# Weight splits in halves beside attention, and memory attention by pairs of tiles, in a hybrid attention and expert block

**Trace summary.** How to read it: one execution, slowest core, us unless ns; L and a number is a source line. 1 busy time by engine, 2 the same in 40 slices (tenths; PEclk the granted TensorE clock), 3 DMA queues, 4 the chain that set the end, 5 groups by cost and what they waited for, 6 DMA issues and landing times.

```text
span 1064.3 us, 12462 instructions
## 1 busy us (share of the span) xinstructions
PE 966.9 (91%) x5027; PEld 593.1 (56%) x5027; DVE 432.3 (41%) x763; ACT 315.1 (30%) x589; POOL 38.0 (4%) x30
## 2 busy tenths in 40 slices
PE   5999899997999999999998299999998989899884
PEld 4889677775777888888876133333333333333222
DVE  3632466678773233334522603232332232323224
ACT  4723456655664232334332001010100000100004
POOL 0190000000000000000000000000000000000000
PEclk9999999999999999999999599999999999989998
DMA  9432121112200723232296899999999999999993
GB/s 296 144 107 71 43 78 26 43 57 80 80 2 1 198 81 119 79 107 91 79 403 291 337 379 427 427 427 426 428 427 429 429 427 430 426 429 427 429 424 127
DMA packets 55896, 258.93 MB, mean 243 GB/s; under 512 B 4365, under 2 KB 33450, under 8 KB 43050
## 3 DMA queue, kind: packets, MB, share of 16 engines
q1 hardware_dynamic: 54410, 253.56, 60.3%
q0 software_dynamic: 1152, 4.19, 1.0%
q10 hardware_dynamic: 288, 0.53, 0.2%
HBM read 254.08 MB, written 4.19 MB: 243 GB/s over the span
## 4 chain that ended last, share of the span: by engine, by line
PE 71%; DMA 17%; DVE 6%; ACT 3%; issue 2%; SPq 1%; ACTq 0%; DVEq 0%; POOLq 0%
PE bank L1337 13%; DMA gu_w<-in_w_up 12%; PE bank L1054 11%; PE bank L1056 11%; PE bank L1055 11%; PE bank L1372 8%; DMA down_w<-in_w_down 2%; PE bank L1097 2%; PE bank L1131 2%; PE bank L1088 2%; PE bank L1316 2%; PE bank L1184 1%; PE bank L1185 1%; PE bank L1186 1%; PE bank L1068 1%
## 5 line engine op out<-in xcount | busy, mean ns | idle before, releaser
L1337 PE MATMUL bank<-gu_w,xs_t 128*64 128x512 f32 x1024 | 236.0, 608 | 11.6 <-DMA gu_w<-in_w_gate 10.5
L1337 PEld LDWEIGHTS bank<-gu_w,xs_t 128*64 128x64 f32 x1024 | 71.5, 139 | 159.0 <-issue 139.2
L1434 DVE TENSOR_TENSOR w_lo<-w_raw,w_hi 128x512 fp32r<-128x512 f32 (+4 forms) x77 | 98.3, 1279 | 124.6 <-ACT w_hi L802 124.6
L1054 PE MATMUL bank<-nt_hi,w_hi 128*128 128x512 f32 x336 | 134.9, 401 | 3.7 <-DVE w_lo L1434 3.4
L1056 PE MATMUL bank<-nt_hi,w_lo 128*128 128x512 f32 x336 | 131.3, 391 | 0.0
L1055 PE MATMUL bank<-nt_lo,w_hi 128*128 128x512 f32 x336 | 131.2, 390 | 0.0
L1372 PE MATMUL bank<-down_w,hidden_t 128*64 128x512 f32 x464 | 107.0, 612 | 8.4 <-ACT hidden_t L999 5.9
L1698 DVE TENSOR_TENSOR h_tok<-bank,h_tok 128x512 f32<-128x512 f32 x120 | 74.4, 683 | 25.7 <-PE bank L1316 25.7
L802 ACT ACTIVATE w_hi<-w_raw 128x512 fp32r<-128x512 f32 (+4 forms) x77 | 81.8, 1065 | 9.3 <-PE bank L1186 6.4
L1054 PEld LDWEIGHTS bank<-nt_hi,w_hi 128*128 128x128 f32 x336 | 63.3, 188 | 23.1 <-issue 9.5
L1372 PEld LDWEIGHTS bank<-down_w,hidden_t 128*64 128x64 f32 x464 | 33.1, 140 | 72.2 <-issue 63.5
(11 more groups left out here) (269 smaller groups left out, 1349.9 us busy)
## 6 DMA issues: line engine op xcount, KB each, us to landing
gu_w<-in_w_up SPq DMA_DIRECT2D x32, 2048.0 KB, 30.0
gu_w<-in_w_gate SPq DMA_DIRECT2D x31, 2048.0 KB, 28.7
down_w<-in_w_down SPq DMA_DIRECT2D x29, 2048.0 KB, 21.4
w_raw<-in_w_in SPq DMA_DIRECT2D x22, 1024.0 KB, 5.0
w_raw<-in_w_mem_kv SPq DMA_DIRECT2D x4, 1024.0 KB, 9.2
w_raw<-in_w_out SPq DMA_DIRECT2D x4, 1024.0 KB, 5.0
last_down<-in_w_down_last SPq DMA_DIRECT2D x4, 1024.0 KB, 22.5
x_tok<-in_x SPq DMA_DIRECT2D x4, 512.0 KB, 11.3
```

Source lines behind the costliest of these rows:

```text
L1054: pe.matmul(ps, l_hi, r_hi, start=(k == 0), stop=False)
L1337: last = pe.matmul(bank[m][CAP * hf:CAP * hf + CAP, :], xs_t[:, 4 * c + k, rows], gu_w[i][2 * m + c][:, k, HALF * hf:HALF * hf + HALF], st ...
L1434: dve.tensor_tensor(w_lo[j % 2][:, part], w_raw[j % 2][:, part], w_hi[j % 2][:, part].bitcast(F32), ALU.subtract).then_inc(w_lo_ready, end ...
```

**Timings so far.**

- time, median of 3 runs: 1069.94 us (1068.33 to 1070.56)
- the profiled execution's own time: 1066.1 us
- its span: 1064.3 us
- TensorE busy (PE): 966.9 us, 91%
- VectorE busy (DVE): 432.3 us, 41%
- ScalarE busy (ACT): 315.1 us, 30%
- HBM read: 254.08 MB, 243 GB/s over the span

**Task.**

```python
n = rmsnorm(h, g_mix)                       # 512 tokens x 1024
z = n @ w_in
q_na, k_na, v_na, c_q, c_kv, k_rope, q_mem, gate_logits = split(z)
y_na  = neighbourhood_attention(q_na, k_na, v_na, na_rpb)      # 8 heads of 64
y_mla = latent_attention(c_q, c_kv, k_rope, ..., w_uq, w_ukv)  # 8 heads of 64 + 32
y_mem = memory_attention(q_mem, mem, g_mem, w_mem_kv)          # 4 heads of 128, 256 memory tokens
gates = sigmoid(gate_logits)
merged = gates[0] * (y_na @ w_o_na) + gates[1] * (y_mla @ w_o_mla) + gates[2] * (y_mem @ w_o_mem)
h = x + merged @ w_out
h = h + expert_choice_ffn(rmsnorm(h, g_ffn), ...)   # 16 experts, 64 tokens each, SwiGLU
out = rmsnorm(h, g_final)
```

**Patch.** Beside attention, the split of a weight tile is put into the list of steps as two halves (1024 of 2048 elements each in a full job) in place of four quarters. The memory branch's units go in pairs, as those of the other branches do: at the even unit TensorE makes the scores of both tiles and VectorE takes the greatest of both; at the odd unit VectorE normalises both. For the neighbourhood and latent branches the new conditions say the same as the old ones. In the closing normalisation, the second half's split result (ye2_lo) now comes after two of the four gain products instead of after all four.

```diff
@@ plan
-                    queued = [("split", st[1] + 2, q, q + 1) for q in range(QUARTERS)]
+                    queued = [("split", st[1] + 2, q, q + 2) for q in range(0, QUARTERS, 2)]
@@ tensor engine, at a unit
                         if UNITS[u][0] == "mla":
-                            if UNITS[u][3] == 0:
+                            if u % 2 == 0:
                                 mla_scores(u)
-                        elif UNITS[u][0] != "na":
-                            scores(u)
-                        elif UNITS[u][3] == 0:
+                        elif u % 2 == 0:
 
                             scores(u)
                             scores(u + 1)
@@ vector engine, at a unit
-                        if UNITS[u][0] == "mem":
-                            greatest(u)
-                        elif UNITS[u][3] == 0:
+                        if u % 2 == 0:
                             greatest(u)
                             greatest(u + 1)
-                    if u is not None and UNITS[u][0] != "mem":
-                        if UNITS[u][3] == 1:
+                        else:
                             normalise(u - 1)
                             normalise(u)
-                    elif unit_at(st, NORM_LAG) is not None and UNITS[unit_at(st, NORM_LAG)][0] == "mem":
-                        normalise(unit_at(st, NORM_LAG))
@@ vector engine, the end
-            for t in range(TB):
+            for t in range(2):
                 gain_first_half(t)
             dve.wait_ge(y_hi_ready, N_EXP + 1)
             dve.scalar_tensor_tensor(ye2_lo[:], bank[5][:], slot_gain[:, N_EXP - 1:N_EXP], ye2_hi[:].bitcast(F32),
                                      ALU.mult, ALU.subtract).then_inc(y_ready, 1)
+            for t in range(2, TB):
+                gain_first_half(t)
```

**Outcome.** The edit hardly moved the run time (-0.38%).

The changed kernel takes 1064.56 us (median of 6 runs, 1063.41 to 1065.87), the kernel before 1068.0 us beside it (6 runs). The ratio is 0.9962, with a 95% interval of 0.9947 to 0.9977: about 4.1 us less (2.5 to 5.7 us going by the interval and the median of before, 1068.0); the two medians themselves differ by 3.4 us.

The account below looks back on a forecast made before the run. Up to the experts TensorE was taken as the chain. First two holes 3.4, third hole 1.5, clock 0.7 and end 0.2 make 5.8 us less: 1064.2 us, range 1061.5 to 1068.0.

Parts of the forecast that it names:

- main mechanism: Attention woven with projections: TensorE sets the pace, and its holes of 2.49, 0.96 and 4.82 us end with a weight split.
- The two first holes: TensorE's holes of 2.49 and 0.96 us, ending with a weight split, should close with halves: 3.4 us.
- The third hole: TensorE's 4.82 us hole: restart about 3 us sooner, but the values wait for the last probabilities' copy; counted 1.5 us.
- the clock behind it: Behind the third hole the clock is granted at 0.89 over 15 us; shorter holes return perhaps 0.7 us.
- Memory units in pairs: Memory branch: pairs change no amount of work and TensorE is full there, so they bring nothing.
- The end: At the end, two of four gains move behind the split but delay the second half's additions: 0.2 us.
- Late probabilities, the case for the other side: Halves block VectorE and ScalarE between softmax steps; transposes late at some ten tiles by 0.8 us net: 1073 us, chance 0.06.

**Why the prediction was right in the sum, and where it missed.**

The prediction said 5.8 us less, at 1064.2 us; measured were about 4.1 us less, 1064.56 us. That the time came within 0.4 us is in part luck: it was counted from 1069.94 us, the median of three runs, and beside the changed kernel the kernel before took 1068.0. The main mechanism held, two of the terms did not, and the loss at the latent units was left out of the sum.

**Main cause.** Two holes of TensorE among the neighbourhood units, 2.49 and 0.96 us, ended only when VectorE had split the last quarters of a weight tile. In halves the splits are through 7.4 and 0.27 us ahead of the products that read them, both holes are gone, and the neighbourhood stage falls from 98.78 to 95.04 us. Put into the kernel before alone, the halves bring 0.9981 of its time; kept in the neighbourhood stage only, beside the rest of the change, the whole takes 0.9936. The changed kernel reaches only 0.9962, because the halves cost about 2.8 us (0.26%, with intervals that overlap a little) beside memory and latent attention. So on the whole the halves bring about half of the gain; the memory units in pairs, told below, bring the other half.

**The two first holes, counted as 3.4 us: right.** The neighbourhood stage is 3.74 us shorter. TensorE's granted clock gave nothing back there: in the kernel before it was 0.72 from 120 to 126 us, in the changed kernel 0.72 from 156 to 162 us.

**The third hole, counted as 1.5 us, and 0.7 us for the clock behind it: wrong; the failed step.** This is TensorE's wait of 4.82 us ahead of the latent projection, in the stretch from the last transposes of memory attention to the first latent scores. The prediction named what would stop the gain, the copy of the last probabilities behind rotations and rotary splits on VectorE, but counted a gain all the same. The split let TensorE go on after 1.92 us in place of 4.82, only for it to stand 4.07 us more ahead of the memory values, until that copy was done (251.91, values from 252.01): 5.99 us idle in place of 4.82. TensorE came to this place some 5 us sooner by the earlier gains, but VectorE's row of rotations, rotary splits and copy, which sets when the values start, is no shorter for the halves: counted from those transposes the copy ends at 8.86 us in place of 7.97, and the values start at 8.96 us in place of 9.24, 0.28 us sooner and not 1.5. With the copy moved ahead of the rotary splits the 4.07 us were gone and the stretch took 13.63 us in place of 17.88, which shows what held the values; it is also 2.05 us less than the 15.68 of the kernel before, near the 2.2 that were counted on. The time itself, 1063.07 us, could not be told from the changed kernel's.

The clock, counted as a gain, was a loss in the profiles: its mean from 247 to 262 us is 0.77 where it was 0.89 before, and 8 value products take 5.51 us in place of 3.03 (255.41 to 258.44 before), while the 12 projection products, which the lower clock met before, take 2.97 in place of 4.42. From the values' start to the first latent scores it took 8.92 and 8.22 us in two profiles of the changed kernel and 8.21 with the halves alone put into the kernel before; it took 6.43 to 6.45 in the three profiles with quarters there. In every profile in which TensorE stood idle directly ahead of the values the lower clock met them, in none of the others; with 16 further products put into that hole the clock fell ahead of them, on the projection, and the values' row shows 3.59 us in place of 6.07, though the kernel at 1064.06 us took no less time as far as the runs can tell. So the stretch lost 1.5 to 2.2 us (17.19 and 17.88 in place of 15.68) where 2.2 were to be won, and the clock's share of it changes from one execution to the next. The Trainium skill, "TensorE: Matmul & The Clock Gate", Part 1: The HAM clock gate, says that the gate follows how busy the engine was recently and that the point of change differs between runs of one kernel. The traces agree on the point of change: the two profiles of the changed kernel show the same 8 products as 6.07 and 5.37 us. On the first they agree in part: here the clock fell behind idle time, but it also fell once with TensorE busy throughout (0.72 from 156 to 162 us).

**Memory units in pairs, counted as nothing since TensorE was said to be full there: wrong.** The pairs alone took the time to 0.9982 of before (0.9968 to 0.9996), about 1.9 us. TensorE was not quite full in the memory stage: waits of 0.26 and 0.55 us (the second for VectorE to split a query tile) are gone with the pairs, and the stage falls from 36.74 to 35.26 us. The rest of these 1.48 us is busy time of TensorE, for which no cause is shown; what the time won beyond them is within the interval. The halves alone win 1.10 us in the same stage, and both together no more than 1.44.

**The end, 0.2 us: too small.** In the closing normalisation the second half's split result came out sooner by the two gain products moved behind it, less a wait of 0.30 us for ScalarE; from the last up products to the end it was 0.56 us less.

**Late probabilities, the case for the other side: it came true in small.** Blocks of twice the length beside softmax were said to make it 1073 us, with transposes late at some ten tiles by 0.8 us (ten times 0.8 less the 5.8 won would give 1072.1). It happened at the first latent units only: VectorE waits 1.27 us until ScalarE has rounded a half, subtracts for 1.23 us and only then normalises, TensorE's transposes wait 1.21 us once for these probabilities, and the latent stage takes 66.06 us in place of 65.05. With quarters there it is 65.07.

The difference came as near as it did since the pairs, which were to bring nothing, made up for part of what the third hole and the latent stage lost. The stages and the end in the two profiles of the changed kernel give 2.5 and 3.2 us less (1.97 and 2.65, with 0.56 for the end); the runs give 4.1, with 2.5 as the lower end. What lies between is not settled; the profiled execution of the kernel before was 1.9 us below that kernel's median, which is a part of it.

**What to carry to other kernels.**

A hole that ends with a split is worth its length only if nothing stands close behind it: before counting it, read which engine's row of work sets the next wait, and whether the change shortens that row. Larger blocks help where the helper engines have slack and the split is what TensorE waits for; beside a softmax that is itself just in time, the same blocks make it late, so here the best size differed by stage: halves beside the neighbourhood units only took 1061.08 us. Compare stages from their own starts: here an opening that differed by 2.1 us hid most of the gain in the spans.

**What the runs showed of the hardware.**

The clock fell with no hole before it. In the changed kernel it was 0.72 from 156 to 162 us, where TensorE is busy without a gap; ahead of it stand 24 products with one column each, the first row:

```profile
154.19 2.74 PE L1248 MATMUL bank<-ones,square 128*128 128x1 f32 x24
156.78 0.52 PE L1097 MATMUL bank<-ident,probs 128*128 128x128 f32 x3
157.24 0.99 PE L1131 MATMUL bank<-probs_t,v_na 128*64 128x128 f32 x12
158.16 1.23 PE L1068 MATMUL bank<-k_na,q_na 64*128 64x256 f32 x4
159.32 0.79 PE L1054 MATMUL bank<-nt_hi,w_hi 128*128 128x512 f32 x1
159.91 0.63 PE L1055 MATMUL bank<-nt_lo,w_hi 128*128 128x512 f32 x1
```

The same products in the kernel before were followed by a clock of 1.00; there it had fallen from 120 to 126 us, behind the hole of 2.49 us.
A half of the weights costs VectorE 1.22 us and a quarter 0.69, so two quarters that stand apart are about 0.15 us dearer; two that follow each other took 1.28 us, 0.06 more. The Trainium skill, "VectorE: DVE Perf Modes", in its section on the TRN2 errata, speaks of a fixed cost for each instruction, and these rows agree. That saving is small: over the whole neighbourhood stage VectorE was busy 60.69 us in place of 61.91, 1.2 us less, where the stage won 3.74.
